# A hybrid decoder layer on eight cores: x^T stored by half tiles, and output scaling put behind the next head's maxima

## The diff under test

In HBM, x^T of a tile was one array of 128 partitions x 8 blocks x 128 values. It becomes two arrays of 128 x 4 x 128, one for each half. A half load then reads one contiguous piece of 256 KB, where it read 128 runs of 2 KB at a distance of 4 KB. A tile load writes two runs of 2 KB to each partition where it wrote one of 4 KB. In the long attention VectorE scaled the finished outputs at the end of each head's turn; now it does so in the next turn, behind that head's first maxima. For head 1 this scaling is that of the four outputs of the short attention, for the others that of one.

```diff
+def shaped_halves(ap):
+    return ap.rearrange("p (h k) s -> p h k s", h=2)
...
                 def tile_load(t):
                     sp.wait_ge(x_lo_done, 2 * t)
-                    sp.dma_start(raw_rows(t), a["xT"][t]).then_inc(x_raw_in, 16)
+                    sp.dma_start(shaped_halves(raw_rows(t)), a["xT"][t].rearrange("h p k s -> p h k s")).then_inc(x_raw_in, 16)
 
                 def half_load(t, n):
                     ks = X_HALVES[n]
                     landed = (x_raw_1_in if t else x_raw_in) if n else x_half_in[t]
-                    sp.dma_start(raw_rows(t)[:, ks], a["xT"][t][:, ks]).then_inc(landed, 16)
+                    sp.dma_start(raw_rows(t)[:, ks], a["xT"][t][n]).then_inc(landed, 16)
...
                 for h in range(1, HEADS):
                     row_max((h, 1, 0))
+                    if h >= 2:
+                        o_gain(*normed(h - 1))
                     low(h - 1)
                     if h >= 2:
                         ck_low(h - 2)
...
                     combine(h, 1)
-                    o_gain(*normed(h))
+                o_gain(*normed(HEADS - 1))
                 ck_low(HEADS - 2)
                 low(HEADS)
...
-        "x": x, "xT": _np.stack([blocks_of(x[t * P:(t + 1) * P].T) for t in range(TILES)]),
+        "x": x, "xT": _np.stack([[blocks_of(x[t * P:(t + 1) * P].T)[:, ks] for ks in X_HALVES] for t in range(TILES)]),
```

## The computation

```python
h = _rmsnorm(x, norm_mix_pre)
proj = h @ w_in                                   # q, k, v, u: 512 columns each
q, k = _rope(q), _rope(k)
a = softmax(q1 @ k1.T) - lam * softmax(q2 @ k2.T) # causal, 4 heads, 2048 keys
o_attn = _rmsnorm(a @ v, subln_gain) * (1.0 - lam_init)
o_pool = _multiscale_pool(u, pool_w, pool_scale)
x = x + _rmsnorm(concat([o_attn, o_pool]) @ w_out, norm_mix_post)
x = x + _rmsnorm(cross(_rmsnorm(x), _rmsnorm(mem)) @ w_co, norm_cross_post)
x = x + _rmsnorm(square(relu(_rmsnorm(x) @ w_up)) @ w_down, norm_mlp_post)
```

## The kernel as it stood

| | |
|---|---|
| median of 3 runs | 600.2 us (597.64 to 676.15) |
| profiled execution | 598.68 us, span 595.9 us on the page |
| spans of the eight cores | 593.2 to 596.5 us |
| TensorE matmul busy | 584.6 us (98%) |
| VectorE busy | 370.2 us (62%) |
| ScalarE busy | 309.1 us (52%) |
| loads of x^T by halves (`half_load`) | 4 of 256 KB, 7.3 us from issue to landing (median) |
| loads of x^T by tiles (`tile_load`) | 14 of 512 KB, 4.2 us |

### Its profile

One profiled execution on the slowest core, in us unless ns is written; L12 is line 12 of the kernel. 1 busy time (PEld: TensorE's weight loads), 2 busy tenths in 40 slices (PEclk: granted clock), 3 DMA queues, 4 the chain that ended last, 5 costly groups with the idle time before them and its releaser, 6 DMA issues.

```text
span 595.9 us, 8717 instructions; the slowest of 8 cores (593.2 to 596.5 us)
## 1 busy us (share of the span) xinstructions
PE 584.6 (98%) x3508; PEld 519.6 (87%) x3508; DVE 370.2 (62%) x539; ACT 309.1 (52%) x507; POOL 35.0 (6%) x83
## 2 busy tenths in 40 slices
PE   8999999999999999999999999999999999999996
PEld 7878898888888888889988999988999998998994
DVE  4666863845755588677756866647754645545524
ACT  5676651454556437677664854535645445345322
POOL 0004010000000000010002100000001000000001
PEclk9999999999999999999999999999999999999999
DMA  8998526423333432233886492552795676675501
GB/s 220 302 312 206 162 75 134 105 76 85 102 115 82 115 97 70 72 95 117 228 250 199 150 288 90 177 141 71 200 268 168 196 203 167 190 210 167 142 0 70
DMA packets 26743, 91.14 MB, mean 153 GB/s; under 512 B 7984, under 2 KB 9008, under 8 KB 19920
## 3 DMA queue, kind: packets, MB, share of 16 engines
q1 hardware_dynamic: 26704, 90.60, 53.4%
HBM read 89.54 MB, written 1.05 MB: 152 GB/s over the span
## 4 chain that ended last, share of the span: by engine, by line
PE 92%; DMA 4%; SPq 2%; DVE 1%; ACT 1%; issue 0%; POOL 0%; DVEq 0%; POOLq 0%; ACTq 0%
PE banks L156 27%; PE banks L158 27%; PE banks L157 27%; PE banks L1536 4%; DMA x_row<-in_x 4%; PE banks L1526 2%; PE banks L1516 2%; PE banks L1517 2%; PE banks L1493 1%; SPq L464 1%; PE banks L1673 0%; SPq L461 0%; ACT x_row L649 0%; SPq L452 0%; PE banks L1758 0%
## 5 line engine op out<-in xcount | busy, mean ns | idle before, releaser
L1284 DVE TENSOR_TENSOR ring_lo<-raws,ring_hi 128x2048 fp32r<-128x2048 f32 x52 | 117.6, 2288 | 34.6 <-ACT ring_hi L763 34.6
L156 PE MATMUL banks<-w_lo,x_hi 128*128 128x512 f32 x256 | 102.0, 398 | 1.5 <-DVE x_lo L1017 1.0
L763 ACT ACTIVATE ring_hi<-raws 128x2048 fp32r<-128x2048 f32 x52 | 97.9, 1914 | 6.8 <-DMA raws<-in_stream 4.5
L158 PE MATMUL banks<-w_hi,x_lo 128*128 128x512 f32 x256 | 99.9, 390 | 0.0
L157 PE MATMUL banks<-w_hi,x_hi 128*128 128x512 f32 x256 | 99.7, 390 | 0.0
L158 PE MATMUL banks<-hT_hi,ring_lo 128*128 128x256 f32 x304 | 86.0, 283 | 0.0
L156 PE MATMUL banks<-hT_lo,ring_hi 128*128 128x256 f32 x304 | 86.0, 283 | 0.0
L157 PE MATMUL banks<-hT_hi,ring_hi 128*128 128x256 f32 x304 | 86.0, 283 | 0.0
L156 PEld LDWEIGHTS banks<-hT_lo,ring_hi 128*128 128x128 f32 x304 | 58.3, 192 | 0.5
L157 PEld LDWEIGHTS banks<-hT_hi,ring_hi 128*128 128x128 f32 x304 | 58.3, 192 | 0.5
L156 PEld LDWEIGHTS banks<-w_lo,x_hi 128*128 128x128 f32 x256 | 48.1, 188 | 11.7 <-DVE x_lo L1017 1.4
(11 more groups left out here) (219 smaller groups left out, 1148.5 us busy)
## 6 DMA issues: line engine op xcount, KB each, us to landing
raws<-in_stream SPq DMA_DIRECT2D x52, 1024.0 KB, 6.5
x_row<-in_x SPq DMA_DIRECT2D x16, 512.0 KB, 6.0
x_raw<-in_xT SPq DMA_DIRECT2D x14, 512.0 KB, 4.2
keys_raw<-in_w_in SPq DMA_DIRECT2D x12, 512.0 KB, 9.9
keys_raw<-in_w_in SPq DMA_DIRECT2D x8, 256.0 KB, 7.5
own_raw<-in_own_xT SPq DMA_DIRECT2D x4, 288.0 KB, 13.0
x_raw<-in_xT SPq DMA_DIRECT2D x4, 256.0 KB, 7.3
own_rows<-in_own_x SPq DMA_DIRECT2D x1, 1024.0 KB, 9.3
```

What stands on the lines that cost most here:

```text
L156: pe.matmul(out, w_hi, x_lo, start=start, stop=False)
L158: return pe.matmul(out, w_lo, x_hi, start=False, stop=stop)
L763: act.activation(ring_hi[ring_slot(j)], raws[raw_slot(j)], ACT.Copy).then_inc(ring_hi_done, 1)
L1284: dve.tensor_tensor(ring_lo[ring_slot(j)], raws[raw_slot(j)], f32(ring_hi[ring_slot(j)]), ALU.subtract).then_inc(ring_lo_done, 1)
```

## On the chip

The kernel needs nearly the same time, 0.28% less.

Timed in turn on the same chips, the kernel before took 598.5 us in the median of 17 runs and the changed one 596.8 us. The ratio is 0.9972, with a 95% interval from 0.9963 to 0.998: about 1.7 us, or 0.3%, faster. Three executions of the kernel before and two of the changed one took over 630 us, the latter two with a granted clock of 0.84 to 0.90 on one die; the ratio leaves the five out.

The account below looks back on a forecast made before the run. The prediction took TensorE, busy 584.6 of 595.9 us, to bound the kernel; about 1 us at the start plus 0.8 us in the attention, 1.8 us off some 599 us, gave 597.2 us, between 594.3 and 600.6 us.

Parts of the forecast that it names:

- The start: TensorE's first products of x: contiguous half loads land sooner, 0.5 to 1.5 us of 2.1 us come back.
- the sum: Whole kernel: about 1 us at the start and 0.8 us in the long attention, 1.8 us off some 599 us.
- The frame: Whole kernel: TensorE's matmuls are neither fewer nor shorter; only its waits at two places, 3.0 us, can be won.
- the two places: TensorE's waits: 1.5 us for x's low part and 0.6 us for a key weight's; 0.9 us for a transposed attention piece.
- The attention: Long attention, second head: maxima come about 1.1 us sooner, and TensorE's wait of 0.9 us should go.
- The later heads: Long attention, heads after the second: each scales one output, about 0.35 us, and TensorE doesn't wait there.
- The tile loads in runs of 2 KB: Later loads of x, two runs a partition: they land far ahead of use, and no TensorE wait names them.
- Matmuls of 0.63 us instead of 0.40 us at the start: Some of TensorE's first matmuls: a denser start might spare a further microsecond, not counted on.

## Review

### Why the prediction was right

The main cause of the 1.7 us (ratio 0.9972, 0.9963 to 0.998) is that TensorE, which bounds the kernel at 98% busy, waits less at two places, and the gains there are separate. With the order of VectorE alone, the long attention got 0.77 us shorter and the ratio was 0.9984 (0.9968 to 1.0001). With the stored layout alone it was 0.9979 (0.9961 to 0.9998), with the attention unchanged. The two points sum to somewhat more than the whole, within the intervals. The mean over all eight cores, less rough than the slowest core, splits in the same way: 0.8 us for either part alone (0.5 to 1.0 and 0.6 to 1.0 us, when whole executions are drawn again), and 1.4 us for both, the latter timed at another time.

That 597.2 us came so near to 596.8 us is in part luck. The start gained 0.9 us between these two traces, but 1.6 us with the layout alone, and a term that the sum left out, a lowered clock at the start, was at work too (point 6).

1. *The frame: TensorE's work doesn't change, so only its waits at the two places can be won, 3.0 us in all.* It held in the main. Both kernels have 3508 matmuls, and the listed waits for x and for the transposed piece went. The list of waits doesn't hold the whole of the start, though: TensorE fills the time ahead of its first product of x with 40 matmuls of ones, and only three of the eight cores had a wait there before; that this product now begins 0.6 us sooner (7.67 instead of 8.25 us, medians of eight cores) shows in the list only in part. And the list was core 1's, the only core of that trace whose matmuls were slowed at the start, beside the busy time of core 6 (584.6 of 595.9 us; core 1 was busy for 585.7 of 596.5 us).

2. *The start: the second tile's first half lands sooner, 0.5 to 1.5 us come back, the rest is given back to the weight pieces behind it.* It held, in mechanism and about in size. That half landed at 6.8 us instead of 8.6 us, the key weight behind it at 8.3 us instead of 10.0 us, and TensorE's lead, 1.7 us at its 51st matmul, shrank at the next group of weights (13.5 against 13.6 us for the fifth piece); its waits for weights grew from 0.8 to 1.4 us (medians of eight cores). What stayed was 0.9 us at TensorE's 1000th matmul. How much is given back varies: with the layout alone the fifth piece landed at 12.6 us, and the 1000th matmul began 1.6 us sooner than before, a little above the range. In the traces of the three kernels with the old halves that matmul began at 203.8 to 204.4 us, of the three with the new ones at 202.7 to 203.5 us (medians of eight cores); their means are 1.1 us apart.

    It is the four half loads: with those alone stored in one piece, and the other fourteen tiles as before, the ratio was 0.9976 (0.9956 to 0.9996). Both kinds of half load consist of 128 runs of 2 KB; only the distance between the runs in HBM differs, 4 KB before and none after. With the DMA engines about equally busy between 4 and 9 us the cores moved 140 GB/s before and 229 GB/s after (medians, key weights included); over the traces it was 140 to 172 GB/s in the three kernels with the old halves and 229 to 234 GB/s in the three with the new ones. Why the spaced runs take longer no run here shows.

    The Trainium skill, "DMA: Bandwidth & Descriptors", section "Latency and other measured facts", reports copies between HBM tensors that are slowed by rows at a distance of large powers of two, with figures from 512 KiB up, and advises to pad that distance or to lay tiles out contiguously. The distance here is far smaller than any of its figures, and the runs agree with the advice; the reason that it infers, aliasing of memory channels, is not tested here.

3. *The attention: maxima 1.1 us sooner, and the wait of 0.9 us goes.* It held. The four scalings took 1.13 us and stood ahead of the second head's maxima; ScalarE sat idle for 1.13 us for these, and the copy that TensorE waited for stood behind the exponential in ScalarE's order. With the scalings behind the maxima these came 1.06 us sooner in core 0 (counted from a transpose of the head before), and TensorE's wait of 0.85 us is gone. Moving the four scalings alone removes it as well.

4. *The later heads: TensorE doesn't wait there.* This failed, by 0.27 us, and the sum of 0.8 us still held within 0.1 us: TensorE gained 0.96 us at the second head, a little more than the 0.85 us of its wait, and lost 0.22 us of this at the third. TensorE reached the third head's values 2.13 us sooner than before (274.33 against 276.46 us), but that head's maxima came only 1.90 us sooner (276.98 against 278.88 us). VectorE's rows suggest why: ahead of the second component's maxima, which the scalings still precede, it had been idle for 0.40 us and no longer is; no run moved the scalings past that point. So a new wait of 0.27 us opened there. With only the four scalings moved, and the single one of 0.34 us left ahead of the third head's maxima, the wait was 0.51 us and the stretch gained 0.50 us instead of 0.77 us: the single scalings counted, though no wait in the trace before pointed to them.

5. *The tile loads in runs of 2 KB cost nothing.* It held as far as the runs can tell: SyncE's issue of one grew from 0.33 to 0.38 us (medians), and the ratios of the layout with all sixteen tiles by halves and with the first two alone, 0.9979 and 0.9976, can't be told apart.

6. *Matmuls of 0.63 us instead of 0.40 us at the start, a possible further gain, not counted.* It was a part of the gain, in some cores. In the trace of before, only core 1 had such matmuls (granted clock 0.83 between 10 and 20 us, 1.00 in the other seven cores). In the timed executions that the ratios use, 36 of 256 cores show such a lowered clock with x^T stored as before, and 2 of 240 with the halves stored in one piece (cores whose mean granted clock is 0.996 or less, as in the four traced cores that had it and in no other). In the kernel before such a core took 596.6 us in the mean, the others 594.9 us. Spread over all cores that is some 0.25 us, an estimate from these means and the 25 of its 168 cores.

### What to carry to other kernels

Where the first loads of a kernel feed its bounding engine directly, store each as one contiguous piece: here a core's DMA engines then moved 229 to 234 GB/s between 4 and 9 us, where they had moved 140 to 172 GB/s (medians of eight cores, three kernels each). In an engine's program order, put what releases another engine (maxima) ahead of what nobody waits for yet (scalings), and then look one round further: TensorE, once earlier, found the next wait, 0.27 us, at a place where it had none. Gains of this size are read from one stretch in the same core, where 0.77 us was the same in all eight cores to 0.1 us, while the timing of the slowest core under the same change (0.9968 to 1.0001) left anything from 0 to 1.9 us open, and the mean over all cores 0.5 to 1.0 us.

### What was not expected

The granted clock at the start differs from core to core within one execution, and a core whose clock fell can set the whole time. In the traced execution of the kernel with the order alone, core 1 took 598.5 us and the next slowest 596.5 us. Its stretches (us, busy us of each engine, granted clock, DMA share, GB/s):

```profile
10.00:15.00 5.00, 4.93 (x15) 3.84 (x15) 4.14 (x7) 3.84 (x6) 0.00 (x0) 0.66 1.03 348
15.00:20.00 5.00, 5.00 (x24) 4.14 (x23) 3.76 (x6) 3.75 (x7) 0.00 (x0) 1.00 0.93 273
```

Between 10 and 15 us the mean of 0.66 is a mixture of the full level, 2.4 GHz, and the lower, 1.2 GHz; 15 matmuls began or ran there, against 24 in the next 5 us at the full level. In the kernel before, core 1 likewise had waited for 1.5 and 0.6 us ahead of its slow matmuls. Such a core was the slowest of its program in three of the six traces, with the order alone, the layout alone and before; in the changed kernel, the one with only the half loads and the one with only the first scaling moved, no core showed it between 10 and 50 us.

The timed executions tell more than the six traces. In the traces, the four cores with a lowered clock at the start are the only ones whose mean granted clock over the whole execution is 0.996 or less. By this mark, in the executions that the ratios use, 25 of 168 cores of the kernel before had it and 11 of 88 with the order alone; with the halves stored in one piece it was 2 of 64 (the layout alone), none of 56 (only the half loads) and none of 120 (the changed kernel). Counted by executions, 22 of 32 had such a core with the old layout and 2 of 30 with the new one. In the kernel before such a core was the slowest in 10 of 21 executions. So the layout makes the lowered clock rarer. How it does so is open: in the four traced cores TensorE had waited 1.5 to 2.1 us at one time before its clock first fell, but four other cores waited 1.8 to 2.0 us and kept the full level.
